# Moving the z projection of the hybrid mixer behind C, with silu(z) held in DRAM, and applying the gating norm's scale and bias behind the gating products

**Profiler page.** One profiled execution on the slowest core, in us unless ns is written; L12 is line 12 of the kernel. 1 busy time (PEld: TensorE's weight loads), 2 busy tenths in 40 slices (PEclk: granted clock), 3 DMA queues, 4 the chain that ended last, 5 costly groups with the idle time before them and its releaser, 6 DMA issues.

```text
span 718.9 us, 12382 instructions; the slowest of 8 cores (711.4 to 718.9 us)
## 1 busy us (share of the span) xinstructions
PE 673.2 (94%) x4407; PEld 603.2 (84%) x4407; DVE 460.0 (64%) x724; ACT 362.3 (50%) x673; POOL 56.1 (8%) x92
## 2 busy tenths in 40 slices
PE   0789999999999999998999999999999999999996
PEld 0444678999899989998999999999999998788885
DVE  2544689878998898637333444322218987788885
ACT  4534854965565488125202111370038947587762
POOL 0000000011111100100010111100000000022000
PEclk9999999999999999999999999999999999999999
DMA  8994102147555676599899999999996607799981
GB/s 234 336 328 155 51 1 66 60 140 178 154 168 166 208 246 228 173 303 332 289 322 340 323 339 337 339 332 342 327 339 233 237 31 258 245 341 338 346 316 29
DMA packets 34794, 171.26 MB, mean 238 GB/s; under 512 B 3728, under 2 KB 7984, under 8 KB 21168
## 3 DMA queue, kind: packets, MB, share of 16 engines
q1 hardware_dynamic: 22736, 126.30, 53.0%
q0 software_dynamic: 11520, 41.95, 18.0%
q10 hardware_dynamic: 480, 2.24, 1.2%
HBM read 169.93 MB, written 0.54 MB: 237 GB/s over the span
## 4 chain that ended last, share of the span: by engine, by line
PE 56%; DVE 15%; DMA 10%; issue 10%; ACT 6%; SPq 2%; DVEq 0%; ACTq 0%; POOLq 0%
PE PS L832 10%; PE PS L819 9%; DMA ring<-units 6%; PE PS L852 6%; PE PS L865 6%; PE PS L794 5%; DMA adar<-ada 4%; DVE arena L1491 4%; PE PS L725 4%; PE PS L594 3%; PE PS L742 3%; DVE adar L1337 2%; PE PS L578 2%; PE PS L938 2%; DVE taps L1740 2%
## 5 line engine op out<-in xcount | busy, mean ns | idle before, releaser
L1337 DVE SCALAR_TENSOR_TENSOR adar<-adar,csil 128x1024 f32<-128x1024 f32 x66 | 80.2, 1219 | 23.0 <-DMA adar<-ada 23.0
L504 POOL DMA_DIRECT2D adar<-ada x66 | 35.0, 531 | 513.6 <-DVE adar L1337 443.9
L1491 DVE SCALAR_TENSOR_TENSOR arena<-arena,few_s 128x1152 f32<-128x1152 f32 (+1 forms) x88 | 69.2, 849 | 2.3 <-ACT arena L1027 1.7
L609 PE MATMUL PS<-u_low,ring_parts 128*128 128x450 f32 x192 | 70.4, 366 | 0.0
L1670 DVE SCALAR_TENSOR_TENSOR sm<-PS,mod,sm 128x158 f32<-128x158 f32 (+1 forms) x32 | 11.0, 364 | 74.6 <-PE PS L832 45.9
L1215 ACT ACTIVATE wd<-sm 128x158 f32<-128x158 f32 (+1 forms) x32 | 9.6, 320 | 93.2 <-DVE sm L1670 93.2
L832 PE MATMUL PS<-big,ring 128*128 128x158 f32 x384 | 52.3, 297 | 0.0
L1784 DVE TENSOR_TENSOR w_lo<-ring,w_hi 128x2048 fp32r<-128x2048 f32 x20 | 45.8, 2292 | 9.6 <-ACT w_hi L1230 9.6
L832 PEld LDWEIGHTS PS<-big,ring 128*128 128x128 f32 x384 | 51.9, 189 | 0.0
L1230 ACT ACTIVATE w_hi<-ring 128x2048 fp32r<-128x2048 f32 x20 | 38.4, 1918 | 12.0 <-PE PS L865 6.4
L819 PE MATMUL PS<-xsw,ring 128*128 128x158 f32 x288 | 39.3, 297 | 0.0
(11 more groups left out here) (311 smaller groups left out, 1571.3 us busy)
## 6 DMA issues: line engine op xcount, KB each, us to landing
ring<-units SPq DMA_DIRECT2D x77, 1024.0 KB, 10.8
adar<-ada POOLq DMA_DIRECT2D x66, 512.0 KB, 6.0
big<-units SPq DMA_DIRECT2D x28, 1024.0 KB, 10.5
prod<-ada POOLq DMA_DIRECT2D x14, 512.0 KB, 15.9
big<-xT SPq DMA_DIRECT2D x8, 675.0 KB, 12.6
ring<-units SPq DMA_DIRECT2D x8, 512.0 KB, 4.9
abc<-acsD SPq DMA_DIRECT2D x8, 316.0 KB, 5.5
prod<-wb SPq DMA_DIRECT2D x2, 512.0 KB, 25.9
```

Of the source, the lines that this page charges most:

```text
L504: pool.dma_start(dst, ada[n]).then_inc(full, 16)
L609: pe.matmul(PS[:, b, 0:SEG], w_high[:, k, :], low, start=False, stop=False)
L1337: dve.scalar_tensor_tensor(out=w, in0=w, scalar=1.0, in1=csil[:, :], op0=ALU.mult, op1=ALU.mult, accum_out=mod[:, t:t + 1]).then_inc(S["ad ...
L1491: ins = dve.scalar_tensor_tensor(out=dst, in0=src, scalar=w, in1=dst, op0=ALU.mult, op1=ALU.add)
```

**Timings so far.**

| what | value |
|---|---|
| median of 3 runs | 722.38 us |
| the profiled execution's own time | 720.79 us |
| its span, slowest core | 718.9 us |
| spans of the 8 cores | 711.4 to 718.9 us |
| granted TensorE clock, mean by core | 0.996 to 0.999 |
| TensorE matmul busy | 673.2 us (94%) |
| VectorE busy | 460.0 us (64%) |
| ScalarE busy | 362.3 us (50%) |
| DMA, mean rate | 238 GB/s |

**Task.**

```python
sh1, sc1, g1, sh2, sc2, g2 = jnp.split(silu_c @ ada_w[i] + ada_b[i], 6, axis=-1)
proj = modulate(h, norm_mix_g[i], sh1, sc1) @ w_in
z, xbc, dt_raw, uv = jnp.split(proj, [o1, o2, o3], axis=-1)
xbc = silu(dwconv_centred(xbc, conv_w, conv_b))          # X, B and C
y, h_f, h_b = ssd_bidirectional(xs, dt_f, dt_b, a_f, a_b, bm, cm, h0_f, h0_b)
y = (y + d_skip * xs) * silu(z)
y_ssd = rmsnorm(y by groups, ssd_norm_g)
gate_u, v = jnp.split(gelu(uv), 2, axis=-1)
v = layernorm(v, sg_ln_g, sg_ln_b)
s = jnp.einsum('gqk,bnkgc->bnqgc', sg_w, v) + sg_b.T[:, :, None]
out = jnp.concatenate([y_ssd, gate_u * s], axis=-1) @ w_out
```

**Modification.** The z units are loaded behind C and projected between C and the second B group, from the columns of the window in `u`. ScalarE writes silu(z) to `xsw` and stores it to DRAM in two halves; SyncE loads it back ahead of the first gu unit, and VectorE multiplies y by it as soon as the scan is done. The gating norm's scale and bias leave the normalised v and are applied to the products: scale per partition as each product is taken, and the bias through row sums of the gating weights, which TensorE makes with two products of ones against 512 columns. silu(c) across all partitions is made by TensorE from a diagonal in place of a broadcast load, seven of the later modulations are made before the X tiles, the last square and the statistics go by segment, the small constants are loaded in another split, and the loop that mixes modulations with dt and B products runs the latter for tile 0 ahead of the modulations of tiles 2 and on. ScalarE copies each first-layer modulation result one step later in its order.

```diff
-UNITS = (... + [("C", 0)] + [("X", m) for m in range(KT)] + [("v", j) for j in range(4)] + [("z", j) for j in range(4)] +
+UNITS = (... + [("C", 0)] + [("z", j) for j in range(4)] + [("X", m) for m in range(KT)] + [("v", j) for j in range(4)] +
...
-EARLY_SLOTS = [j % RING0 for j in range(KT)] + [0] + [1, 0] * (KT // 2) + [1, 0, 2, 3] + [1, 0, 2, 3] + [1, 0, 2, 3]
+EARLY_SLOTS = [j % RING0 for j in range(KT)] + [0] + [1, 2, 3, 0] + [1, 0] * (KT // 2) + [1, 0, 2, 3] + [1, 0, 2, 3]
...
 # SyncE
+                if (kind, m) == ("gu", 0):
+                    sp.wait_ge(S["z_stored"], 16 * 2)
+                    sp.wait_ge(S["conv_done"], len(ITEMS))
+                    sp.dma_start(zin.rearrange("p k c -> p (k c)"), zD).then_inc(S["z_loaded"], 16)
...
-                first, rest = slice(0, FEW["tri"][0]), slice(*FEW["tri"])
+                cut = FEW["par"][0] + PAR["mlp_g"]
+                first, rest = slice(0, cut), slice(cut, N_FEW)
...
-                if no == UNIT_NO["ada0", 2]:
+                if no == UNIT_NO["ada0", 3]:
                     sp.dma_start(w_b[:, 4:8, :]...).then_inc(S["wb_rest"], 16)
-                if no == UNIT_NO["ada0", 4]:
+                if no == UNIT_NO["ada0", KT - 1]:
                     sp.dma_start(few[:, rest], few_d[:, rest]).then_inc(S["few_rest"], 16)
-                if no == UNIT_NO["ada0", KT - 1]:
-                    sp.dma_start(csil[:, :], cvec.partition_broadcast(P)).then_inc(S["c_loaded"], 16)
...
 # TensorE
+            pe.wait_ge(S["c_diag"], 1)
+            for i in range(2):
+                pe.matmul(PS[:, C_BANKS[i], :], ones, csil[:, i * D // 2:(i + 1) * D // 2], start=True, stop=True).then_inc(S["c_rows"], 1)
+            pe.wait_ge(S["sq_added"], 3)
+            fill(8, 4)
...
+            dt_products(0)
+            pe.wait_ge(S["wb_loaded"], 16)
+            b_products(0, 0, NSEG)
+            ada_products(2)
+            dt_products(1)
+            ada_turn(2)
+            b_products(1, 0, NSEG)
+            ada_products(3)
...
             project("C", 1)
+            for m in range(KT):
+                gate("z", m, u[:, :, H2:H2 + WIN])
             project("B", 1)
...
             pe.wait_ge(S["uwin_ready"], 1)
             for m in range(KT):
-                gate("z", m)
-
-            for m in range(KT):
-                gate("gu", m)
-                if m == 3:
+                gate("gu", m, uwin)
+                if m == 5:
+                    pe.wait_ge(S["sg_loaded"], 16)
+                    for i in range(2):
+                        ins = pe.matmul(PS[:, 5 + i, :], ones, sgw[:, 4 * i:4 * i + 4, :], start=True, stop=True)
+                    ins.then_inc(S["sgw_summed"], 1)
+                if m == 1:
...
 # ScalarE
+            for m in range(KT):
+                read(("z", m))
+                act.activation(xsw[:, m, :], PS[:, BANK["z", m], 0:WIN], ACT.Silu).then_inc(read_by["act"], 1)
+                if m % 4 == 3:
+                    act.wait_ge(read_by["act"], READ["z", m][1])
+                    act.dma_start(zD[:, (m - 3) * WIN:(m + 1) * WIN], xsw[:, m - 3:m + 1, :]...).then_inc(S["z_stored"], 16)
             rows_high(1)
             x_weights_high(0)
...
 # VectorE
+            dve.wait_ge(S["z_loaded"], 16)
+            dve.wait_ge(S["y_ready"], KT)
+            for m in range(KT):
+                dve.tensor_tensor(y[:, m, :], y[:, m, :], zin[:, m, :], ALU.mult).then_inc(S["yz_ready"], 1)
...
             for c in range(3):
-                steps.mark(dve.tensor_scalar(v[c], v[c], mv[:, c, 0:1], vr[:, c:c + 1], ALU.subtract, ALU.mult))
-            for c in range(3):
-                steps.settle(but=2)
-                steps.mark(dve.tensor_tensor(v[c], v[c], by_rows(sgln[:, 0, :]), ALU.mult))
-            for c in range(3):
-                steps.settle(but=2 - c)
-                dve.tensor_tensor(v[c], v[c], by_rows(sgln[:, 1, :]), ALU.add).then_inc(S["v_ready"], 1)
+                dve.tensor_scalar(v[c], v[c], mv[:, c, 0:1], vr[:, c:c + 1], ALU.subtract, ALU.mult).then_inc(S["v_ready"], 1)
...
+            dve.wait_ge(S["sgw_summed"], 1)
+            steps.mark(dve.tensor_tensor(sgt, PS[:, 5:7, :]..., sgp[:, KT:2 * KT]..., ALU.mult))
+            for o, q0, n in ((0, P - HC, HC), (HC, 0, P), (HC + P, 0, HC)):
+                ins = dve.tensor_tensor(sgb[:, :, o:o + n], sgb[:, :, o:o + n], sgt[:, :, q0:q0 + n], ALU.add)
...
-                dve.tensor_tensor(sgb[:, g, :], PS[:, BANK["s", g], 0:WIN], sgb[:, g, :], ALU.add).then_inc(read_by["dve"], 1)
+                dve.scalar_tensor_tensor(out=sgb[:, g, :], in0=PS[:, BANK["s", g], 0:WIN], scalar=sgp[:, g:g + 1], in1=sgb[:, g, :],
+                                         op0=ALU.mult, op1=ALU.add).then_inc(read_by["dve"], 1)
```

More of the change, by code:

```diff
@@ L83 @@
 CONV_TILE = {"X": 0, "B": KT, "C": KT + GROUPS}
-UNITS = ([("ada0", j) for j in range(KT)] + [("C", 0)] + [("X", m) for m in range(KT)] + [("v", j) for j in range(4)] + [("z", j) for j in range(4)] +
+UNITS = ([("ada0", j) for j in range(KT)] + [("C", 0)] + [("z", j) for j in range(4)] + [("X", m) for m in range(KT)] + [("v", j) for j in range(4)] +
          [("gu", j) for j in range(4)] + [("out", j) for j in range(8)] + [("w1_0", j) for j in range(16)] +
@@ L105 @@
 SQ_IN = (0, 1, 2, 3, 1, 2, 3, 1)
-SQ_SUMS = ((5, 0), (6, 1))
+C_BANKS = (3, 7)
+SQ_SUMS = ((KT - 3, 0, 0), (KT - 2, 1, 1))
 def segments_of(kind, i):
@@ L118, in _plan @@
     for kind, i in ITEMS:
+        if (kind, i) == ("B", 1):
+            for m in range(KT):
+                PLAN.append((("z", m), m % 3, "act", UNIT_NO["z", m // 2]))
         u = None if kind == "B" else UNIT_NO[kind, 0 if kind == "C" else i]
@@ L197 @@
 MODS_X = [(0, 0, 0, 0, 0, 1), (0, 0, 1, 0, 1, 1)] + [(1, 1, 1, 0, 1, 1)] * 5 + [(0, 0, 1, 0, 0, 1)]
-MODS_V, MODS_Z, MODS_H2, MODS_END = 5, 2, 9, KT - 1
-MODS_H1 = N_ADA - N_ADA0 - sum(sum(m) for m in MODS_X) - MODS_V - MODS_Z - KT - MODS_H2 - MODS_END
-ADA_SMALL = sum(sum(m) for m in MODS_X) + MODS_V
+MODS_HEAD, MODS_EARLY, MODS_V, MODS_H2, MODS_END = 2, 5, 5, 9, KT - 1
+MODS_H1 = N_ADA - N_ADA0 - MODS_HEAD - MODS_EARLY - sum(sum(m) for m in MODS_X) - MODS_V - KT - MODS_H2 - MODS_END
+ADA_SMALL = MODS_HEAD + MODS_EARLY + sum(sum(m) for m in MODS_X) + MODS_V
 ADA_BUF, ADA_LOADS, ADA_PREV = [], [], []
@@ L248 @@
 FEW, N_FEW = {}, 0
-for _name, _k in (("par", NPAR), ("wdt", KT * 2 * HEADS), ("rec", 4 * HEADS), ("halo", NT * 4 + WC), ("tokm", NDT * 2), ("tri", N_TRI)):
+for _name, _k in (("wdt", KT * 2 * HEADS), ("halo", NT * 4 + WC), ("par", NPAR), ("rec", 4 * HEADS), ("tokm", NDT * 2), ("tri", N_TRI)):
     FEW[_name] = (N_FEW, N_FEW + _k)
@@ L495, in _ @@
         def _(pool):
-            pool.wait_ge(S["u_ready"], KT - 1)
+            pool.wait_ge(S["u_ready"], KT - 2)
             for t in range(N_ADA0, N_ADA):
@@ L552, in _ @@
             pe.wait_ge(S["tri_loaded"], 16)
-            for n, (added, buf) in enumerate(SQ_SUMS):
-                pe.wait_ge(S["sq_added"], added)
+            pe.wait_ge(S["c_diag"], 1)
[3 more added lines that the diff above has]
+            fill(8, 4)
+            for n, (added, by_segment, buf) in enumerate(SQ_SUMS):
                 for s in range(NSEG):
+                    pe.wait_ge(S["sq_added"], added + by_segment * s)
                     ins = pe.matmul(PS[:, s, 0:SEG], ones, sqx[buf][:, s * SEG:(s + 1) * SEG], start=n == 0, stop=n == 1)
@@ L558, in _, with dt_products @@
                         ins.then_inc(S["sq_used"], 1)
[L559 to L571, removed]
+            ada_products(0)
+            fill(3, 4)
+            ada_turn(0)
+            fill(4, 4)
+            ada_products(1)
+            fill(3, 4)
+            ada_turn(1)
+            def dt_products(k):
                 pe.wait_ge(S["u_ready"], k + 1)
@@ L576, in _, with b_products @@
                     ins.then_inc(group_done, 1)
-                for s in range(NSEG):
+            def b_products(k, s0, s1):
+                for s in range(s0, s1):
                     ins = pe.matmul(PS[:, BANK["B", 0, s], 0:SEG], w_b[:, k, 0:P], u[:, k, s * SEG:(s + 1) * SEG], start=k == 0, stop=k == KT - 1)
@@ L580, in _ @@
                         ins.then_inc(group_done, 1)
-                if k + AHEAD < KT:
-                    ada_turn(k + AHEAD)
+            pe.wait_ge(S["par_loaded"], 16 * N_PAR_LOADS)
+            dt_products(0)
[6 more added lines that the diff above has]
+            ada_products(3)
+            dt_products(2)
+            ada_turn(3)
+            ada_products(4)
+            b_products(2, 0, NSEG)
+            ada_turn(4)
+            for k in range(3, KT):
+                if k + 2 < KT:
+                    ada_products(k + 2)
+                if k == 4:
+                    pe.wait_ge(S["wb_rest"], 16)
+                dt_products(k)
+                b_products(k, 0, NSEG)
+                if k + 2 < KT:
+                    ada_turn(k + 2)
             def project(kind, i):
@@ L620, in turn_tiles, with gate @@
```

(90 more changed lines are left out.)

34 lines of the change are left out of this document (13 added, 21 removed).

**Forecast.** TensorE was taken to bound the kernel, busy 673 of 719 us. The terms 2.4 + 2.8 + 1.0 + 1.5 - 1.9 - 1.0 gave 4.8 us saved, so 717.6 us, range 712.5 to 722.5 us.

**After the run.** Run time went down by 0.65%.

The changed kernel takes 718.94 us (median of 7 runs), against 722.38 us before. The ratio of the two is 0.9935, with a 95% interval of 0.9914 to 0.9956, so the change saves about 4.7 us. In three of the seven runs, the profiled one among them, some cores ran at a lower granted clock and took over 20 us longer; the ratio leaves such runs out while the median has them in, and of the profiled one, where it was cores 0 and 1, only cores 2 to 7 are read.

The account below looks back on a forecast made before the run.

Parts of the forecast that it names:

- z only moves: The z products, now between C and the second B group: they cost the same wherever they stand, 17.4 us, moved and not removed.
- The wait of 2.4 us for a gu unit: TensorE's wait for weights of the gate u: goes with z's 4 MB out of the later stretch, gain 2.4 us.
- the adaLN waits: TensorE's 3.1 us wait for adaLN units: smaller first constants and tile 0's products ahead end nearly all, gain 2.8 us.
- the sums by segment: First idle stretch of TensorE, 22.9 us until the first squares are summed: squares and sums by segment give about 1 us.
- VectorE's lead: Before the X tiles: VectorE gains 17 us, spends about 8.5 us on seven modulations; 1.5 us of parting waits saved.
- Behind C no wait for z's weights: Loading of z behind C: the rings are free there (DMA share 0.06), so no wait was expected.
- The two products for the weight sums: Two added TensorE products of 512 columns over the gating weights: a cost of about 1.9 us.
- 1 us of new waits in the gating stage: Statistics of y, v's norm and the new bias hide behind only gu's 17 us instead of 35: 1 us allowed.
- The way to a slower kernel: ScalarE parts x only after eight silu(z); X and s products wait several us, ending near 725 us; slower given 0.10.

**Why the prediction was right, step by step.**

The forecast was 717.6 us (712.5 to 722.5), faster; measured were a ratio of 0.9935, which is 717.7 us on 722.38, and a median of 718.94 us. The main cause of the outcome: the change shortens or closes waits for DMA in which TensorE stood idle. Those for adaLN units, the longest near 41 us, cost 1.4 to 3.2 us by core before (on the slowest core 3.1 us, and 1.6 us more at the low clock behind the longest) and at most 1.2 us on cores 2 to 7 after; the one for a gu unit (weights of the gate u) near 338 us cost 0.3 to 3.5 us and is gone. The slowest cores, whose span is what is timed, had both long (2.4 us at their longest adaLN wait and 2.4 us at gu on core 7, 2.4 and 3.5 us on core 5). Core 7's span went from 718.9 to 713.7 us; the mean of cores 2 to 7 went from 715.7 to 712.8 us. "The start" below is the change up to the end of the first B group: loop order, smaller first loads, sums by segment, silu(c) by TensorE.

- z only moves, 17.4 us. It held: 17.3 us in its new place.
- The wait of 2.4 us for a gu unit ends. It held: no core has it after, nor with z and the norm changed and the start left as before, a kernel that measured 0.9952 of before. The forecast read one core. Over all cores the wait was 0.3 to 3.5 us, and it counts because it is long on the slowest: in that kernel the slowest core's span fell by 3.3 us and the mean of the cores by 1.7 us. Moving z is not the only thing that shortens it: with the start without the early modulations, and z in its old place, it was at most 0.8 us on any core.
- The start gives 2.8 us for the adaLN waits and 1.0 us for the sums by segment. The sum, 3.8 us, was close to the 4.5 us of core 7 and the 3.6 us in the mean of six cores, but misses cancel in it. The sums by segment ended 0.9 us earlier (29.0 against 29.9 us). The adaLN waits cost 4.7 us on core 7 and not 3.1 us, since the low clock came with them: 16 products took 1.94 us right behind the longest and 1.07 us one tile later. And 1.1 us went to two new waits for ScalarE's copies of the modulations. Which of the two means that the forecast lumped together closes the wait is not settled. With the order alone it was gone or at most 0.5 us on seven of eight cores, but the first B group ended only 0.6 us earlier in their mean. With the smaller loads alone it stayed at 2.0 to 3.4 us on four cores, the group ended 1.6 us earlier, and the time did not change measurably (0.9985, 0.9963 to 1.0006). With both, and z in its old place, it was 2.9 to 3.7 us on four cores.
- VectorE's lead, won because z's 17.4 us now keep TensorE busy ahead of the X tiles, gives 1.5 us. This is the term that was mis-sized: it gave 0.3 us. On core 7 the X tiles took 0.9 us less and the first one came 0.6 us later, behind a wait of 0.5 us for ScalarE ahead of the second B group, and the wait of 1.1 us for the last parting stayed as it was. The lead is also not free slack. The change spends it: the first low rows of x are made from 101.5 us on, 9.9 us ahead of the first X product, against 85.2 us and 12.7 us before.
- Behind C no wait for z's weights was expected. None came.
- The two products for the weight sums cost 1.9 us. They took 1.88 us, from the timeline after:

```profile
336.47 1.88 PE L787 MATMUL PS<-xw,eye_s 128*128 128x512 f32 x4
```

- 1 us of new waits in the gating stage. On core 7 it was 0.6 us, for a ScalarE read ahead of the first gu product. Nothing waited for the bias: it was ready at 341.4 us and s began at 342.5 us.
- The way to a slower kernel was ScalarE parting x only after the silu(z). Such a wait did not come. But a danger stood next to it: with the start changed, seven modulations, the softplus and two convolutions ahead of VectorE's parting of x, and z left in its old place, TensorE idled 11.9 us ahead of the first X product and the kernel was 1.2% slower. The forecast counted the 8.5 us of the modulations as what VectorE's lead of 17 us pays for, and left out the softplus and the convolutions, 14.4 us, that the change puts in front of the parting as well; of the modulations only 4.6 us stood in that stretch. No run shows that the early modulations buy anything: the start without them and with VectorE's old order, z in its old place, measured 0.9942 of before.
- The norm's change was booked as a plain cost of 1.9 us, and its benefit left out. With the norm put back, the stretch up to the first gating product s was 1.6 us shorter on four of eight cores, but on the slowest TensorE waited 2.1 us for v, was then at half clock for 8 us, and that core's span was 720.9 us. There VectorE had been idle for 9.8 us behind a late load of the gating weights, which that kernel's norm waits for without using them; the two passes took 6.9 us. So what the change insures the slowest core against is a late load, and a norm that waits for its own load alone might do as well, which was not tried. No ratio could be measured for it.

That the total came out so close, 4.8 us forecast against 4.7 us measured, is partly luck: on core 7, whose span fell by 5.2 us, the start gave 0.7 us more than forecast and the new waits in the gating stage took 0.4 us less, VectorE's lead gave 1.2 us less, and 0.5 us came in stages that the sum did not have.

Of the clock the Trainium skill says, in "TensorE: Matmul & The Clock Gate", part 1 on the clock gate, that the throttled state is the default and activity releases it. The trace agrees: before the change the granted clock was 1.00 (2.4 GHz) until 43.5 us and 0.62, a mix of both levels, in the 4.5 us that followed 2.4 idle us; on one core of the kernel with the gating norm put back it was 0.50 (1.2 GHz) for 8 us after a wait of 2.1 us. A wait as long does not always bring it: with the smaller loads alone core 7 waited 2.8 us and its clock read 1.00 afterwards.

What stays open: how the gains of the parts overlap (the start without the early modulations measured 0.9942 of before, z with the norm 0.9952, all together 0.9935), whether the loop's order or the smaller loads shorten the adaLN waits, and what the early modulations are worth within the full change, which was not tried.

**What to carry to other kernels.**

Where the slowest of several cores is timed, read a wait on all of them: one that is 0.3 us on one core and 3.5 us on another is worth its long end, and work moved away from a loaded queue can pay more there (3.3 us here) than in the mean of the cores (1.7 us). A block of TensorE work that needs nothing new (here z) is cover: put it where VectorE and ScalarE must prepare the next stage, and check what else in the same change leans on it before taking either out alone. Where several loads count on one semaphore, whoever waits for one waits for the last of them: 9.8 us here. Behind a wait of TensorE look at the granted clock of the next stretch before pricing the wait.

**What was not expected of the hardware.**

- A wait of 2.1 to 2.4 us was followed by a granted clock of 0.50 to 0.62 in the next 4.5 to 8 us, in two kernels, while another wait of 2.8 us left it at 1.00. What decides it was not tried.
- The same program starts differently from core to core: the first B group ended between 70.6 and 74.7 us before the change, on eight cores with the same loads in the same order.
- Three loads issued together, of 1.0, 0.6 and 0.5 MB, landed 10.1, 14.2 and 20.5 us after their issue on one core and 7.1, 11.0 and 12.9 us on another, in one execution.
